# Two halo columns of a depthwise convolution: added by VectorE, or put in by ScalarE as a bias

**Profiler page.** The page is one execution under the profiler, slowest core; times in us unless marked ns, Lnnn a source line. Parts: engine busy times, 40 slices in busy tenths (PEclk is TensorE's granted clock), DMA queues, the critical chain, the costliest instruction groups (busy, mean ns, idle before and its releaser), DMA issues.

```text
span 2432.1 us, 33710 instructions; the slowest of 8 cores (2414.9 to 2432.1 us)
## 1 busy us (share of the span) xinstructions
PE 2163.7 (89%) x11964; PEld 1024.1 (42%) x12192; DVE 1231.4 (51%) x1279; ACT 1240.4 (51%) x1697; POOL 465.4 (19%) x540
## 2 busy tenths in 40 slices
PE   4989887978999999899997998889889999998895
PEld 1434444443434444344443454444433444443342
DVE  3453443354338870898054534343436497349823
ACT  1335887755465631545232578785456555243421
POOL 1100000010104440444010100001200244124420
PEclk9989999989999999999998999999999999999998
DMA  9645111663424553556465631054622455435633
GB/s 206 128 83 129 40 40 46 164 85 50 63 37 70 79 83 60 88 100 118 68 129 121 133 93 40 14 159 65 103 35 39 70 74 88 73 60 101 111 56 98
DMA packets 139810, 206.83 MB, mean 85 GB/s; under 512 B 56192, under 2 KB 70784, under 8 KB 139648
## 3 DMA queue, kind: packets, MB, share of 16 engines
q0 software_dynamic: 72160, 122.52, 34.7%
q1 hardware_dynamic: 67488, 82.14, 11.0%
HBM read 295.63 MB, written 23.07 MB: 131 GB/s over the span
## 4 chain that ended last, share of the span: by engine, by line
PE 60%; DVE 12%; issue 11%; ACT 10%; DMA 4%; SPq 3%; POOL 0%; DVEq 0%; ACTq 0%; POOLq 0%
PE psum L335 26%; PE psum L1220 12%; PE psum L324 7%; SPq L588 2%; PE psum L725 2%; PE psum L663 2%; DVE UU L1272 2%; DVE GT L1272 2%; PE psum L692 2%; DMA WS<-w_up 2%; PE psum L207 2%; PE psum L428 1%; PE psum L660 1%; ACT PP L761 1%; DVE XA L307 1%
## 5 line engine op out<-in xcount | busy, mean ns | idle before, releaser
L335 PE MATMUL psum<-HB,WS 128*128 128x512 bf16 x1631 | 365.6, 381 | 30.0 <-DVE UU L1269 21.9
L335 PE MATMUL psum<-HA,WS 128*128 128x512 bf16 x1632 | 360.7, 379 | 13.2 <-DMA WS<-w_up 6.8
L1220 PE MATMUL psum<-G,WD 128*128 128x512 bf16 x1380 | 307.0, 379 | 1.5
L374 ACT ACTIVATE SQY<-psum 128x1024 bf16<-128x1024 f32 x96 | 98.3, 1024 | 369.1 <-PE psum L1220 251.1
L1313 POOL TENSOR_TENSOR G<-GT,UU 128x1024 bf16<-128x1024 f32 x88 | 220.7, 2508 | 206.9 <-ACT GT L1245 94.1
L335 PEld LDWEIGHTS psum<-HB,WS 128*128 128x128 bf16 x1664 | 162.2, 98 | 230.3 <-issue 39.8
L335 PEld LDWEIGHTS psum<-HA,WS 128*128 128x128 bf16 x1664 | 161.8, 98 | 207.0 <-issue 13.8
L1220 PEld LDWEIGHTS psum<-G,WD 128*128 128x128 bf16 x1408 | 137.7, 98 | 166.2
L1235 ACT ACTIVATE GT<-psum,PAR 128x1024 f32<-128x1024 f32 x88 | 106.3, 1208 | 117.8 <-PE psum L335 75.3
L537 DVE TENSOR_TENSOR RT<-psum,CSN 128x512 f32<-128x512 f32 x128 | 80.9, 682 | 162.5 <-PE psum L324 161.5
L1272 DVE SCALAR_TENSOR_TENSOR GT<-psum,PAR,GT 128x1023 f32<-128x1023 f32 x88 | 112.7, 1281 | 96.4 <-ACT GT L1235 90.5
(11 more groups left out here) (151 smaller groups left out, 3144.5 us busy)
## 6 DMA issues: line engine op xcount, KB each, us to landing
WS<-w_up POOLq DMA_DIRECT2D x176, 256.0 KB, 3.9
WD<-w_dn POOLq DMA_DIRECT2D x64, 352.0 KB, 4.4
VR<-vd SPq DMA_DIRECT2D x24, 768.0 KB, 4.9
WS<-w_in POOLq DMA_DIRECT2D x64, 256.0 KB, 5.5
XA<-xT SPq DMA_DIRECT2D x16, 512.0 KB, 11.2
XB<-xT SPq DMA_DIRECT2D x16, 512.0 KB, 15.0
WS<-w_out POOLq DMA_DIRECT2D x32, 256.0 KB, 4.0
WS<-w_mkv POOLq DMA_DIRECT2D x32, 256.0 KB, 5.2
```

Source lines behind the costliest of these rows:

```text
L335: mm = pe.matmul(ps[b + tq], WS[:, s, kc, :], rhs(kc, tq), start=kc == 0, stop=kc == 7)
L374: act.activation(out=SQY[:, slot, :], in_=pair(bk.bank(tile)), func=AF.Square).then_inc(*bk.hit("sq", ("sq", nm, oc)))
L1220: mm = pe.matmul(ps[b + tq], WD[:, n % 3, i, :], G[:, gc, tbs(tq)], start=gc == 0, stop=gc == NGC - 1)
```

**Old kernel.**

- time, median of 3 runs: 2436.39 us (lowest 2431.85)
- the profiled execution: time, span: 2433.7 us, 2432.1 us
- mean granted TensorE clock, by core: 0.965 to 0.973
- busy share of the span: TensorE, weight loads: 89%, 42%
- busy share: VectorE, ScalarE, GpSimd: 51%, 51%, 19%
- 1030 to 1090 us (second half, layer 0): TensorE, VectorE, ScalarE, GpSimd busy: 53.43, 56.41, 30.23, 25.91 us
- 2210 to 2280 us (second half, layer 1): the same: 60.32, 66.17, 28.57, 33.99 us

**Computes.**

```python
h = rms_norm(x, g_ffn_pre[l])
u = causal_dwconv(h @ w_up[l], ffn_conv_w[l], ffn_conv_b[l])   # width 3 along the sequence
gt, up = jnp.split(u, 2, axis=-1)                              # 2816 channels each
y = (jax.nn.gelu(gt) * up) @ w_down[l]
x = x + rms_norm(y, g_ffn_post[l])
```

**Change tried.** ScalarE writes the first two columns of a second-half tile one by one, each with its own bias from `FIX`, and the remaining 1022 with the convolution's bias. `dve_fix` adds the convolution's bias to both columns of `FIX` for all 44 tiles at once. VectorE's addition on each tile (44 for each layer) and its wait are gone. `HT` is 1024, `TB` 512.

```diff
             if h == 0:
                 act.copy(out=FIX[:, cc, 0:2], in_=psum[:, b * TB + HT - 2:b * TB + HT]).then_inc(*bk.hit("halo", ("halo", l, cc)))
-            act.activation(out=conv_buf(gc, which), in_=pair(b), func=AF.Identity, bias=par(l, "ffn_conv_b", cc),
+            out = conv_buf(gc, which)
+            if h:
+                for w in bk.due("act", ("fix", l)):
+                    act.wait_ge(*w)
+                for t in range(2):
+                    act.activation(out=out[:, t:t + 1], in_=psum[:, b * TB + t:b * TB + t + 1], func=AF.Identity, bias=FIX[:, cc, t:t + 1],
+                                   scale=par(l, "ffn_conv_w", 3 * cc + 2))
+            act.activation(out=out[:, 2 * h:HT], in_=psum[:, b * TB + 2 * h:b * TB + HT], func=AF.Identity, bias=par(l, "ffn_conv_b", cc),
                            scale=par(l, "ffn_conv_w", 3 * cc + 2)).then_inc(*bk.hit("ug", ("ug", tile)))
...
-            if h:
-                for w in bk.due("dve", ("fix", l)):
-                    dve.wait_ge(*w)
-                dve.tensor_tensor(out=out[:, 0:2], in0=out[:, 0:2], in1=FIX[:, cc, 0:2], op=ALU.add).then_inc(*bk.hit("tap", ("fixed", tile)))
-                for w in bk.due("dve", ("fixed", tile)):
-                    dve.wait_ge(*w)
...
+        bias = PAR[:, l, PC["ffn_conv_b"]:PC["ffn_conv_b"] + 44]
...
-        dve.tensor_tensor(out=FIX[:, :, 0], in0=FIX[:, :, 0], in1=FIX[:, :, 2], op=ALU.add).then_inc(*bk.hit("fix", ("fix", l)))
+        dve.tensor_tensor(out=FIX[:, :, 0], in0=FIX[:, :, 0], in1=FIX[:, :, 2], op=ALU.add).then_inc(*bk.hit("fix", ("fix_b", l)))
+        for w in bk.due("dve", ("fix_b", l)):
+            dve.wait_ge(*w)
+        for t in range(2):
+            ins = dve.tensor_tensor(out=FIX[:, :, t], in0=FIX[:, :, t], in1=bias, op=ALU.add)
+        ins.then_inc(*bk.hit("fix", ("fix", l)))
```

**Predicted.** VectorE was taken to set the pace in the up-projections' second halves; 7 us from layer 1 and 7 or 12 from layer 0 gave 14 to 19 us, taken as 15, with ScalarE uncharged: 2421 us, range 2410 to 2433.

**Effect.** Faster: a run takes 0.56% less time than it did.

| | before | after |
|---|---|---|
| median, 6 runs each | 2458.31 us (2431.85 to 2727.92) | 2530.56 us (2418.35 to 2727.40) |
| ratio after to before | | 0.9944, 95% interval 0.9922 to 0.9965 |
| the profiled execution: time, span of its slowest core | 2433.7 us, 2432.1 us | 2418.35 us, 2416.7 us |
| median span of the 8 cores in it | 2423.5 us | 2409.8 us |

In four of the six executions of the kernel after, the cores of one die were granted a lower TensorE clock (0.82 to 0.95 against 0.97) and the time rose to as much as 2727 us; the kernel before has such executions too, which moves both medians, so the ratio compares executions without that. It says 13.6 us less (0.0056 of 2433 us), interval 8.5 to 19 us: faster, by a little over half a per cent.

The account below looks back on a forecast made before the run.

Parts of the forecast that it names:

- step of 15.85 us: Second halves of the up-projections: the halo addition recurs in VectorE's chain every 15.85 us, for about seven groups of four tiles.
- 14 to 19 us: Whole program: the forecast gain, 14 to 19 us depending on where layer 0's hold-up goes; 15 us was taken.
- 7 us per layer: Second half of each layer: dropping one addition of 0.26 us per tile saves 1.0 us per four tiles.
- so I count nothing for it: ScalarE's added writes in second halves: some 0.4 us per tile, 35 us in the program, charged at nothing.
- two-column writes of 0.16 us: ScalarE's two added activations per second-half tile, each priced like a two-column copy, some 0.4 us with gaps.
- The way to the other side: Second halves: VectorE comes to wait for ScalarE's later writes, adding 0.4 us to most of 88 tiles, about 2460 us.
- TensorE's 14.0 us: Layer 0's second half: TensorE's floor for four tiles, from 10.74 us for 49 matmuls; 1.8 us less per cycle.
- the larger of the two cases: Layer 0's second half: the hold-up behind GpSimd's product goes with the addition, saving 12 us; if it moves, only 7.
- about all that the change can give: TensorE's matmuls of second halves, whole program: idle 30.0 us, of which 21.9 behind VectorE, as the limit of the gain.

**Where the prediction was right, and which steps failed.**

**What bounds.** It was said that VectorE sets the pace in the second halves of the feed-forward layers, with a step of 15.85 us for four tiles, so that VectorE's additions lie on the path and 14 to 19 us can be gained. That was right. With the additions dropped and nothing in their place the two stretches shrank by 12.8 and 9.4 us, 22 us together (ratio 0.9913).

**The main cause.** The kernel got 13.6 us faster because VectorE's additions, which had cost 22 us, are gone, while ScalarE's new writes cost 8.8 us. The additions cost more by a collision than by themselves. With the additions kept, but with one operand read from PSUM so that GpSimd's product could not hold them up (the halo's part is left out), 9.0 us went in layer 0 and 3.1 us in layer 1, 12.1 us in all (ratio 0.9954). The other 10 us of the 22 went only when the additions were left out altogether. In layer 1 this part, 6.3 us, is their own time: a step takes 15.83 us with them and 14.79 without, four times 0.26 us, and "7 us per layer" had been forecast; the 3.1 us are two additions that were held up there too, which the forecast had not counted. In layer 0 the own time alone costs nothing in the middle of the stretch, where one step is like the next: without the hold-up a step is at TensorE's 14.24 us with the additions still in it. The 3.8 us that they still cost there lie in other steps; on four of the eight cores one addition into the residual was then held up instead (3.38 us).

**The step that failed.** It was said that ScalarE is half idle and runs ahead, "so I count nothing for it". As long as VectorE set the pace that held: with ScalarE's three pieces alone, the additions kept, the time was the same (1.0002), in layer 0 partly because the later writes moved the additions off the product on five of the eight cores. But the change takes VectorE out of the way, and then ScalarE is next: the change is 8.8 us slower in the two stretches than the additions merely dropped. The forecast took two-column writes of 0.16 us, like a copy; the change makes single-column ones, which take 0.35 us each and delay the tile by 0.49 us. In layer 0 that delay reaches TensorE through the squares that ScalarE makes between tiles, which TensorE's statistics matmuls wait for; with the squares put one tile earlier, 4.3 of layer 0's 6.0 us came back (161.1 to 156.8 us). Another 1.4 us in each layer lies in the first eight tiles (32.1 against 30.7 us, 30.8 against 29.4); in layer 0 the chain of waits of the change runs through ScalarE there. The remaining 1.7 us are within the spread between executions. In the middle of layer 1's stretch nothing is lost: a step takes 14.79 us with the pieces as without.

**The way to the other side.** The forecast named it: ScalarE's writes become what is waited for, 0.4 us on most of 88 tiles, about 2460 us. That came true in kind, but it cost 8.8 us, less than the 22 us of the additions, and the kernel got faster.

**The floor.** It was said that layer 0's step would fall to TensorE's 14.0 us. The statistics matmuls were left out of that: with them TensorE's own step is 14.24 us, measured with the additions dropped. With the change it was 14.73 us. So the hold-up did go, as the larger of the two cases had it, but layer 0 gave 6.8 us and not 12.

**The sum.** 15 us was forecast and 13.6 us measured (8.5 to 19), because two errors nearly cancel: 22 us were to be had and not 14 to 19, and ScalarE's 8.8 us were not charged. The 22 us were on the page: of TensorE's idle time before these matmuls 21.9 us are put down to VectorE, which the forecast itself called about all that the change can give before it added up 14 to 19. The size is right by luck more than by its terms. The predicted 2421 us lies beside two of the six executions (2418 and 2420 us), but the median of the six, 2531 us, is far outside the stated range of 2410 to 2433 us. The forecast started from a median of three runs, 2436 us, and its range had no room for executions as long as either kernel had (up to 2728 us); that part of the miss is not of the change's making.

**What to carry to other kernels.**

A tiny instruction can cost as much as a large one if it has to wait for something that a neighbour holds; look at the longest of a group in the timeline and not at its median, and ask which operand makes it wait. When work moves from the engine that sets the pace to one that is ahead, price it twice, against the old limit and against the one that follows, and trace what else the second engine makes in that order: here the squares for the next norm, not the tile itself, brought half of the price back (4.3 of 8.8 us). An experiment that only adds the new cost to the old kernel can say "free" and mislead; the one that only removes the old cost gave the real comparison.

**What the runs showed of the hardware.**

A VectorE instruction with both operands in SBUF waits until GpSimd's product (two operands in SBUF, 2.36 us) has ended, however short it is: the addition on two columns took up to 2.36 us beside it, and 0.15 us without it. The convolution's taps, one operand in PSUM and one in SBUF, took their 1.28 us beside the same product, and the addition took 0.15 us in the middle of it once one operand came from PSUM. It isn't bound to one instruction: the scaling of the post-norm waited as well (1.90 us, not 1.28), and when the scaling ran first, the product took 3.25 us and not 2.36 (in the kernel with each addition twice).

The Trainium skill, page "SBUF — State Buffer", section "SBUF: two separate sides", has such a rule: VectorE and GpSimd share a pair of ports as an exclusive lock, which a VectorE instruction with two SBUF inputs takes against a GpSimd operation that reads SBUF, and the other side blocks until it is free. By that rule, the traces agree: 0.15 us with one SBUF operand, up to 2.36 us with two.

A write of a single column by ScalarE with a bias from SBUF took 0.35 us, and two of them put off the write of the tile by 0.49 us (2214.03 to 2214.52 us in the trace after).

The Trainium skill, page "ScalarE: Activation LUTs", section "Rules for kernel authors", gives about 0.3 us for each activation with its bias as a pointer, and about 0.83 ns for each element on top. The trace agrees: 0.35 us for one column.
